# Value units as seven block products, and reordered joints, last groups and first loads, in a two-block sequence model

## The diff under test

It has five parts. (1) The value units of each first-block layer become seven block products (values_product): first_tsum holds sums of the inputs, vsum sums of the weights, and value_sum adds the products up, all on VectorE, save one copy on ScalarE. (2) At the joints into stages 1 and 3 two products of group 2 ("early") are taken before the second tile is transposed, into a bank of their own, and no longer inside the group loop. (3) last_group works by token tile, its relu and square both on ScalarE, and the down products of tile 0 come before the last up tile. (4) In the last boundary tile 0 is finished before tile 1 is summed. (5) The second half of x is loaded after the first unit, the first two units are loaded without the columns that no product reads, and ScalarE squares the second half of x after it has scaled the first.

```diff
             for s in range(SLOTS):
-                sp.dma_start(raw[:, s, :], units[s, :, :]).then_inc(landed[s], 16)
+                w = [t.rearrange("p (k n) -> p k n", k=4)[:, :, 0:MLA_IN if s <= U_MLA1 else 512] for t in (raw[:, s, :], units[s, :, :])]
+                sp.dma_start(w[0], w[1]).then_inc(landed[s], 16)
+                if s == U_MLA0:
+                    sp.dma_start(xt[:, 1, :], x[0, P:S, :]).then_inc(x_in[1], 16)
...
-            for t in range(NT):
-                act.wait_ge(x_in[t], 16)
-                x_square(0, t)
+            act.wait_ge(x_in[0], 16)
+            x_square(0, 0)
             act.wait_ge(pre_in, 16 * DEPTH)
             layer_input(0, 0, 0, KC)
+            act.wait_ge(x_in[1], 16)
+            x_square(0, 1)
...
-                wait_used(act, T1 * l, U_V1)
-                for t in range(NT):
-                    act.activation(vBC[:, t, :], G[t][:], ACT.Copy).then_inc(v_ready.sem, 1)
+                act.wait_ge(vp_ready.sem, vp_ready.at(l, 1))
+                act.activation(vBC[:, 1, S:], G[0][:, 0:S], ACT.Copy).then_inc(v_ready.sem, 1)
...
+                    if t == 1 and s in EARLY_BANKS:
+                        act.wait_ge(up_half.sem, up_half.at(s // 2, 1))
+                        act.activation(early[:, 0:2].rearrange("p i n -> p (i n)"), EARLY_BANKS[s][:, 0:S], ACT.Copy).then_inc(
+                            prod_ready.sem, 1)
...
-                act.activation(relu[:, 0], A[0][:, 0:S], ACT.Relu).then_inc(relu_ready.sem, 1)
-                wait_used(act, 0, UP[lay][SEVEN])
-                act.activation(relu[:, 1], A[2][:, 0:S], ACT.Relu).then_inc(relu_ready.sem, 1)
+                for i, (t, c) in enumerate(itertools.product(range(NT), range(2))):
...
+                    act.activation(relu[:, c, tile], LAST_BANKS[i][:, 0:P], ACT.Relu).then_inc(relu_ready.sem, 1)
+                    act.wait_ge(relu_ready.sem, relu_ready.at(lay, 2 + i))
+                    act.activation(hid[:, SEVEN % 3, c, tile], relu[:, c, tile], ACT.Square).then_inc(hid_ready.sem, 1)
...
+                b = [[hT[:, 4 * k:4 * k + 4, t * P:(t + 1) * P] for t in range(NT)] for k in range(2)]
+                ch.do(dve.tensor_tensor(first_tsum[:, 0], b[0][1], b[0][0], ALU.subtract))
+                ch.do(dve.tensor_tensor(first_tsum[:, 2], b[1][1], b[0][1], ALU.subtract))
+                ch.sync(1)
+                ch.do(dve.tensor_tensor(first_tsum[:, 1], b[1][1], first_tsum[:, 0], ALU.subtract))
+                ch.sync()
+                dve.tensor_tensor(first_tsum[:, 3], b[1][0], first_tsum[:, 1], ALU.subtract).then_inc(vsum_ready.sem, 1)
...
                 taps(0, 12)
+
+                wait_landed(dve, T1 * l, U_V0)
+                wait_landed(dve, T1 * l, U_V1)
+                a = [[value_weights(c, k) for k in range(2)] for c in range(2)]
+                ch.do(dve.tensor_tensor(vsum[0], a[1][0], a[1][1], ALU.add))
+                ch.do(dve.tensor_tensor(vsum[2], a[0][0], a[1][0], ALU.subtract))
+                ch.sync(1)
+                ch.do(dve.tensor_tensor(vsum[1], vsum[0], a[0][0], ALU.subtract))
+                ch.sync()
+                dve.tensor_tensor(vsum[3], a[0][1], vsum[1], ALU.subtract).then_inc(vsum_ready.sem, 1)
                 ada_unit(l, 3)
                 taps(12, 20)
...
+                way, turned = vBC[:, 1, S:], vBC[:, 0, S:]
+                dve.wait_ge(v_ready.sem, v_ready.at(l, 1))
+                ch.do(value_sum(0, 0, way, G[0][:, S:]))
+                dve.wait_ge(vp_ready.sem, vp_ready.at(l, 2))
+                ch.do(value_sum(1, 1, way, G[1][:, 0:S]))
+                ch.sync()
+                value_sum(0, 1, way, G[1][:, S:]).then_inc(v_ready.sem, 1)
+                dve.wait_ge(vp_ready.sem, vp_ready.at(l, 3))
+                dve.wait_ge(v_ready.sem, v_ready.at(l, 2))
+                ch.do(value_sum(1, 0, way, A[2][:, S:]))
+                ch.sync()
+                ch.do(value_sum(1, 1, turned, A[2][:, S:]))
+                ch.do(value_sum(0, 1, turned, A[2][:, 0:S]))
+                dve.wait_ge(vp_ready.sem, vp_ready.at(l, 4))
+                ch.sync(1)
+                value_sum(1, 0, vBC[:, 1, 0:S], A[3][:, 0:S]).then_inc(v_ready.sem, 1)
                 taps(20, TAPS)
                 ada_unit(l, 4)
...
                 residual_sum(0)
                 scaled(0)
+                finished(0)
                 residual_sum(1)
-                finished(0)
                 scaled(1)
...
-                unit_n(T1 * l, U_V0, hT, G[0:2], 0)
-                unit_n(T1 * l, U_V1, hT, G[0:2], 1)
+                values_product(l)
...
+            def values_product(l):
...
+                product(G[0][:, 0:S], lambda k: hT[:, k, 0:P], value_weights(0, 0))
+                product(G[0][:, S:], lambda k: hT[:, 4 + k, 0:P], value_weights(0, 1)).then_inc(vp_ready.sem, 1)
+                pe.wait_ge(vsum_ready.sem, vsum_ready.at(l, 2))
+                product(G[1][:, 0:S], lambda k: first_tsum[:, 1, k], vsum[1]).then_inc(used[U_V0 % SLOTS], 1)
+                product(G[1][:, S:], lambda k: first_tsum[:, 2, k], vsum[2]).then_inc(vp_ready.sem, 1)
+                pe.wait_ge(upc_ready.sem, upc_ready.at(l, 6))
+                product(A[2][:, 0:S], lambda k: first_tsum[:, 3, k], value_weights(1, 1)).then_inc(used[U_V1 % SLOTS], 1)
+                product(A[2][:, S:], lambda k: first_tsum[:, 0, k], vsum[0]).then_inc(vp_ready.sem, 1)
+                product(A[3][:, 0:S], lambda k: hT[:, 4 + k, P:S], vsum[3]).then_inc(vp_ready.sem, 1)
...
+                pe.wait_ge(v_ready.sem, v_ready.at(l, 3))
                 for i, (src, h0, b) in enumerate(((qn, 0, A[2]), (qn, 2, A[3]), (kn, 0, A[1]), (kn, 2, A[2]))):
...
                 wait_landed(pe, 0, n)
-                pe.wait_ge(prod_ready.sem, prod_ready.at(s // 2, 2 * SEVEN - 2))
-                for c in range(2):
...
+                pe.wait_ge(prod_ready.sem, prod_ready.at(s // 2, 2 * SEVEN - 1))
+                last_up_tile(0, 0).then_inc(last_up.sem, 1)
+                pe.wait_ge(bank_free.sem, bank_free.at(s // 2, 1))
+                last_up_tile(0, 1).then_inc(last_up.sem, 1)
+                pe.wait_ge(seven_ready.sem, seven_ready.at(s // 2, 1))
+                last_up_tile(1, 0).then_inc(last_up.sem, 1)
+                wait_landed(pe, 0, m)
                 if s == 3:
                     pe.wait_ge(w_gated, 2)
...
+                last_down_tile(0)
+                last_up_tile(1, 1).then_inc(used[n % SLOTS], 1)
+                last_down_tile(1).then_inc(used[m % SLOTS], 1)
...
+                up_products(s, up[2], 2, "early")
                 stage_tile(s, 1)
...
                 for g in range(SEVEN - 1):
                     n = up[g + 1]
+                    if g > 1:
+                        up_products(s, n, g + 1, "first tile")
                     if g > 0:
-                        up_products(s, n, g + 1, "first tile")
                         up_products(s, n, g + 1, "half")
```

More of the change, by code:

```diff
@@ L266, in build @@
         OUT_S = [ct_qn[:, D:D + 512], flat4(kn)[:, 0:512], flat3(th), flat4(va)]
+        early = sb("early", [P, 4, P])
+        EARLY_BANKS = {1: G[3], 3: G[1]}
         view2 = views()
@@ L313, in build @@
         ident_in, pre_in = sem("ident_in"), sem("pre_in")
-        const_in, rel_in, relb_in, line_in, bias_ready, rr_out, y_out = (sem(n) for n in (
-            "const_in", "rel_in", "relb_in", "line_in", "bias_ready", "rr_out", "y_out"))
+        const_in, rel_in, relb_in, line_in, rr_out, y_out = (sem(n) for n in (
+            "const_in", "rel_in", "relb_in", "line_in", "rr_out", "y_out"))
         layer_in, sm_in, gb_in = event("layer_in", 16), event("sm_in", 16), event("gb_in", 16)
@@ L336, in build @@
         qk_ready = event("qk_ready", 4)
-        v_ready = event("v_ready", 2)
+        v_ready = event("v_ready", 3)
         z_ready = event("z_ready", 2)
@@ L358, in build @@
         osq_ready, sso_ready = event("osq_ready", 4), event("sso_ready", 2)
-        zeros_ready, att_zero = sem("zeros_ready"), sem("att_zero")
+        fixed_ready = sem("fixed_ready")
         colb_ready, gla_in, lnrow_in, line2_in = (sem(n) for n in ("colb_ready", "gla_in", "lnrow_in", "line2_in"))
@@ L365, in build @@
         tp_ready = event("tp_ready", 4)
-        y_part, eps_ready = sem("y_part"), sem("eps_ready")
+        y_part = sem("y_part")
         var_ready, root_ready = event("var_ready", NT), event("root_ready", NT)
@@ L376, in build @@
             "og_psum", "og_sq", "og_ready", "ogp_ready", "yg_ready"))
[L377 removed]
+        relu_ready, hid_ready = event("relu_ready", 5), event("hid_ready", SEVEN + 4)
         hsum_ready, wsum_ready, seven_ready = event("hsum_ready", SEVEN), event("wsum_ready", SEVEN), event("seven_ready", 1)
[L379 removed]
+        up_half, prod_ready = event("up_half", SEVEN), event("prod_ready", 2 * SEVEN - 1)
         tsum_ready, usum_ready = event("tsum_ready", 3), event("usum_ready", SEVEN - 1)
```

(120 more changed lines are left out.)

8 lines of the change are left out of this document (3 added, 5 removed).

## What the kernel has to compute

```
# first block, layer l
h = rms_norm(x, pre_norm_g[l]); u = h @ w_in[l]
u_mla, u_sb, u_moba, u_conv, u_gate = split(u)
qb, kb, vb = split(u_sb, 3); qc, kc, vc = split(u_moba, 3)   # vb, vc: the value units
y = concat(mla, stick_breaking(qb, kb, vb), moba(qc, kc, vc), conv) * silu(u_gate)
x = x + rms_norm(y @ w_out[l], post_norm_g[l])
# second block, layer i
x = layer_norm(ALPHA * x + (1 + g1) * mixer(x * (1 + sc1) + sh1))
y = square(relu(u @ ff_w1[i])) @ ff_w2[i],  u = x * (1 + sc2) + sh2
x = layer_norm(ALPHA * x + (1 + g2) * y)
```

## Where the time went without the edit

| what | value |
| --- | --- |
| median of three runs | 982.24 us |
| the profiled execution's own time | 980.1 us |
| its span in the trace | 978.3 us |
| TensorE busy | 955.8 us, 98% of the span |
| VectorE busy | 786.9 us, 80% |
| ScalarE busy | 205.1 us, 21% |
| 16 DMA engines, hardware queue | 53.6% of their span |
| granted TensorE clock, mean | 0.998 of full speed |

### One profiled run, no edit

One profiled execution on the slowest core, in us unless ns is written; L12 is line 12 of the kernel. 1 busy time (PEld: TensorE's weight loads), 2 busy tenths in 40 slices (PEclk: granted clock), 3 DMA queues, 4 the chain that ended last, 5 costly groups with the idle time before them and its releaser, 6 DMA issues. The chain is left out here.

```text
span 978.3 us, 14238 instructions
## 1 busy us (share of the span) xinstructions
PE 955.8 (98%) x5290; PEld 708.8 (72%) x5290; DVE 786.9 (80%) x1819; ACT 205.1 (21%) x502; POOL 85.0 (9%) x100
## 2 busy tenths in 40 slices
PE   8999999999999999999999999999999899999996
PEld 5858755858766998757777777579995677777763
DVE  2797798696688898999999888856888877766687
ACT  4134324124323222111000000022222200000001
POOL 2100000100001000000002000046830000000000
PEclk9999999999999999999999999999999999999999
DMA  9955653855555766474779777625443354554511
GB/s 367 381 204 197 227 203 139 353 196 232 194 199 210 286 231 259 172 300 142 249 282 355 273 258 255 231 87 189 156 174 136 106 189 172 215 173 172 173 44 43
DMA packets 30300, 206.03 MB, mean 211 GB/s; under 512 B 3639, under 2 KB 3820, under 8 KB 6684
## 3 DMA queue, kind: packets, MB, share of 16 engines
q1 hardware_dynamic: 26972, 191.59, 53.6%
q0 software_dynamic: 3264, 13.57, 3.9%
HBM read 204.08 MB, written 1.07 MB: 210 GB/s over the span
## 5 line engine op out<-in xcount | busy, mean ns | idle before, releaser
L1945 PE MATMUL bank<-hT,raw 128*128 128x256 f32 x736 | 162.5, 380 | 0.0
L1945 PEld LDWEIGHTS bank<-hT,raw 128*128 128x128 f32 x736 | 138.9, 190 | 21.2 <-issue 2.4
L949 DVE CUSTOM_DVE_ANT_0 raw<-raw,crow 128x1024 f32<-128x1024 f32 x96 | 113.2, 1223 | 7.0 <-DMA raw<-units_dram 5.6
L2287 PE MATMUL bank<-yT,arena 128*128 128x512 f32 x224 | 100.8, 593 | 0.1
L2287 PE MATMUL bank<-raw,arena 128*128 128x512 f32 x180 | 86.8, 593 | 0.0
L2287 PEld LDWEIGHTS bank<-yT,arena 128*128 128x128 f32 x224 | 42.5, 190 | 54.0 <-issue 51.9
L2314 PEld LDWEIGHTS bank<-hT,raw 128*128 128x128 f32 x416 | 50.5, 192 | 12.4 <-issue 12.4
L815 ACT ACTIVATE arena<-bank 128x512 f32<-128x512 f32 x28 | 16.7, 597 | 194.1 <-PE bank L2314 194.1
L2314 PE MATMUL bank<-hT,raw 128*128 128x128 f32 x416 | 50.6, 275 | 0.0
L991 DVE SCALAR_TENSOR_TENSOR arena<-arena 128x256 f32<-128x256 f32 x120 | 49.2, 487 | 0.1
L2314 PE MATMUL bank<-arena,gateT 128*128 128x128 f32 x336 | 42.1, 275 | 0.0
(11 more groups left out here) (469 smaller groups left out, 1762.9 us busy)
## 6 DMA issues: line engine op xcount, KB each, us to landing
raw<-units_dram SPq DMA_DIRECT2D x180, 1024.0 KB, 4.9
arena<-ln_rows_dram POOLq DMA_DIRECT2D x4, 1024.0 KB, 5.3
arena<-gate_scratch POOLq DMA_DIRECT2D x4, 512.0 KB, 5.5
arena<-att_line_dram POOLq DMA_DIRECT2D x4, 512.0 KB, 5.6
arena<-small_dram POOLq DMA_DIRECT2D x2, 896.0 KB, 10.4
xt<-x_dram SPq DMA_DIRECT2D x2, 512.0 KB, 4.3
arena<-post_g_dram POOLq DMA_DIRECT2D x2, 512.0 KB, 7.9
kst<-consts_dram SPq DMA_DIRECT2D x1, 608.0 KB, 14.2
```

What stands on the lines that cost most here:

```text
L949: ins = dve.tensor_tensor_reduce(out=w, in0=w, in1=crow[:], scale=1.0, scalar=0.0, op0=ALU.mult, op1=ALU.add, accum_out=dst[:, c:c + 1])
L1945: mm = pe.matmul(b[:, c * S:(c + 1) * S], raw[:, s, k * 256 + c * P:k * 256 + (c + 1) * P], act_t[:, k, :], start=(k == 0), stop=(k == KC ...
L2287: mm = pe.matmul(SB[i][:], x, y, start=g == 0, stop=stop)
```

## Timing with the edit

The edit hardly moved the run time (+0.20%).

The changed kernel takes 983.64 us, the median of 20 runs (981.50 to 986.04), beside 981.62 us for the kernel before in 20 runs on the same chip (980.97 to 983.21). The ratio is 1.0020, with a 95% interval of 1.0013 to 1.0027: slower by 2.0 us.

What follows compares the result with a forecast made beforehand. The prediction took TensorE as the bound, busy 955.8 of 978.3 us. Its terms summed as 982.24 + 6.8 - 4.2 = 984.8 us; it predicted 984.5 us, range 979.5 to 988.5.

Steps and rivals of the forecast that it cites:

- The rival of the forecast: First block: VectorE's added sums fit its idle time, TensorE never waits for them, 974.6 us; faster by over 0.2% given 0.22.
- Products saved: First-block value units on TensorE: seven block products take 7/8 of 13.90 us, 1.7 us less per layer, 3.4 in two.
- Waits in layer 0: First block, layer 0: TensorE waits about 1.7 us for weight sums, 1.5 for the value sums' bank, 3.4 at the masking.
- Waits in layer 1: First block, layer 1: about 3.7 us of TensorE waits in all, VectorE having 3.2 us idle ahead of the masking.
- The whole of the value part: Block one: TensorE's added waits less the saved products, 10.2 - 3.4 = +6.8 us.
- Joints: Early products fill two of four joint waits, but the gain is given back in group 2; about -0.3 us remains.
- The split last group at the third joint: Third joint: the split last group shows token tile 0 earlier, -1.9 us.
- The end: End of the kernel: tile 0's 1.28 us output leaves the path of tile 1, -1.3 us.
- First loads: Loads at the kernel's start: -0.7 us.

## Review

### Why the prediction was right

Forecast were 984.5 us, slower, in a range of 979.5 to 988.5; measured were 983.64 us, 2.0 us slower than before. The main cause is VectorE's added work ahead of the masking in the first block: taking the value units by seven block products costs 6.4 us (the changed kernel takes 977.28 us with eight products put back), and the other four parts give back 4.35. Most of the cost is TensorE's waiting for the masking, 2.93 and 2.34 us in the two layers: with 20 of the 22 convolution taps ahead of the masking left out, so that VectorE came in time, both waits were gone and the kernel with seven products took 976.30 us. That is 7.3 us less, of which the two waits are 5.3; the other 2.0 lie ahead of the taps in the trace. The rival of the forecast, that VectorE's sums would fit into its idle time and the kernel end at 974.6 us, did not come true; with the seven products alone the kernel before went from 981.63 to 987.59 us.

The mechanism was as forecast; that the number came so near is in part luck. The terms add up to 984.8 us, and nothing is said of the step to 984.5; they start from the 982.24 us of three runs, where 20 runs gave 981.62. Term by term:

- **Products saved.** Forecast 3.4 us in two layers, one product in eight. TensorE's busy time is 2.9 us less with seven products than with eight (953.9 and 956.8 us). Right, and a little less than forecast.
- **Waits in layer 0.** Forecast 1.7 us for the weight sums, 1.5 for the bank behind the value sums and 3.4 for the masking; measured 1.18, 0.99 and 2.93. All three came, in their places, each some 0.5 us shorter. The first is no fixed price: in the trace of the kernel with the seven products alone it is 0.83 us, and with the taps left out, where a unit of weights landed 1.8 us sooner, there is none. Net of the saved product layer 0 lost 3.94 us, forecast were 4.9.
- **Waits in layer 1.** This step was mis-sized: forecast 3.7 us of waits, net +2.0; measured one wait of 2.34 us, for the masking, net +0.83. Neither the weight sums nor the bank held TensorE there.
- **The whole of the value part.** Forecast +6.8, measured +6.4 by the medians, but +4.77 in the two profiled traces. The sum of the forecast came near the median with terms that were too large in the traces; what filled the gap in the median was not in it, and that is luck. The profiled execution of the changed kernel shows no fall of the clock at its waits. Of the 20 runs of the changed kernel, the seven at a mean clock of 0.998 have a median of 982.62 us, and the one at 0.993 took 986.04.
- **Joints.** Forecast -0.3 us for the early products, since what they fill is missing later. Right: -0.12 and -0.13 us in the traces of before and after, and without them the kernel takes 983.47 us, the same. The wait of 1.7 us at the joint became one of 1.5 us in group 2, which ends 0.1 us after VectorE's last weight sum for it.
- **The split last group at the third joint.** Forecast -1.9 us, measured -1.70 from the one trace to the other; no run took it alone. Right.
- **The end.** Forecast -1.3 us, measured -0.47. The output of token tile 0 was to leave the path of tile 1. It was taken ahead of tile 1's sum and no longer behind it, but it came late: in ScalarE's program the relu and square of the last up tile stand ahead of tile 0's squares of deviations, and there they waited 4.60 us for TensorE. Tile 0's mean was there at 968.3 us, its squares began at 969.53, and VectorE stood for 1.15 us. The forecast looked at VectorE's order and left out ScalarE's. This is read from the trace; no run moved ScalarE's work.
- **First loads.** Forecast -0.7 us, without a row for it; at the start of the value units the changed kernel is 0.18 us later than before, while the runs with eight products or with fewer taps are 0.62 and 0.54 us earlier there with the same loads, and the run without the early products 0.28 us later. The gain is as large as what one execution differs from another, and no run isolated it. In the changed kernel's trace the first two units, cut to 704 KB from 1 MB, landed 8.4 us after their issue (median), and TensorE waited for them 0.64 and 0.61 us; before, it waited 0.9 us in all.

What stays open is how much of the medians is the clock. In the profiled executions the changed kernel takes 5.5 us more than with eight products put back (982.72 and 977.23): about 4.8 us of that is the value part and 0.8 a later start of the value units. The medians give 6.4, because the changed kernel's profiled execution lies 0.9 us below its median. The seven runs of the changed kernel at a mean clock of 0.998 have a median 5.3 us above 977.28; the other 1.0 us goes with the runs at a lower clock, but no experiment held the waits and set the clock.

The clock is in the other half of the sum too. By the medians the four other parts bring 4.35 us, near the 4.2 forecast; in the profiled executions they bring 2.9 (980.1 and 977.23 us). The kernel before, which has the joint waits and no masking wait, scatters itself: in the experiments' 16 runs its clock was 0.994 to 0.998, the five fastest, 979.92 to 981.29 us, at 0.997 or 0.998 and the two slowest, 983.07 and 983.18, at 0.994. No term of the forecast was a clock.

### What to carry to other kernels

A block product saved on a full engine is worth its time only where the engine that makes the sums is early at every later handover; here 19.3 us of sums on VectorE took 2.9 us from TensorE, and most of the loss (5.3 of 7.4 us of waits) came not at the sums but up to 16 us after the last value sum, at a result that had had some 3.5 us to spare. Before adding such sums, follow the paying engine's queue to its next results that the full engine needs, and move or shorten what stands between; here leaving out 20 of 22 taps took the waits away, and whether the same taps could stand behind the masking was not tried. When an operation is moved ahead of a wait, look where it is missing afterwards, and look at the order of each engine on the way, ScalarE's too.

### What the runs showed of the hardware

A short wait of TensorE can cost more than its length, in some executions and not in others. After 2.93 us of idle time in layer 0 the granted clock was 1.00 throughout in the changed kernel's profiled execution; in the kernel with the seven products alone it was 0.63 and 0.80 in the next two windows of 3 us after a wait of the same 2.93 us, and the work up to the scores took 1.7 us more. After a wait of 1.93 us at a joint it was 0.50 in a window of 2 us, that is 1.2 of 2.4 GHz, in the kernel without the early products, and 8 transposes that took 1.09 us elsewhere in that run took 1.75; after the same 1.93 us the kernel before had 1.00 there and took 1.09. The Trainium skill, page "TensorE: Matmul & The Clock Gate", section "What's actually happening", says that the granted clock has two states, 4 and 8 pulses of 8; the 0.50 and 1.00 of these windows agree.

The scatter goes with it: the kernel with seven products alone ran at mean clocks of 0.990 to 0.998 and took 984.62 to 990.86 us, the slowest at the lowest clock, while the two kernels with neither masking waits nor joint waits above 0.2 us, the one with eight products put back and the one with fewer taps, ran at 0.997 to 0.998 and took 977.03 to 978.25 and 975.34 to 976.67. The masking waits are not needed for it: the kernel before has only the joint waits, up to 1.9 us, and ran at 0.994 to 0.998. The waits of 1.5 us in group 2 stand in both quiet kernels. A kernel with such waits has to be timed often, and one profile of it may show the waits without their price.
